# A two-layer hybrid decoder step: layer begins and tail reordered, the S5 tables cut in pieces, other buffers for the last residuals

### Which function is being tuned?

```python
h = rmsnorm(x, norm_g)
p = jnp.einsum('btd,de->bte', h, w_in).astype(f32)
qa, fa, ia, za, qb, kb, vb, zb, rb, uc, zc = jnp.split(p, _split_points(), axis=-1)
o_a, s_hg_new = gated_recurrence(q_a, k_a, ia, log_f, s_hg)            # chunkwise, 6 heads
o_a = head_rmsnorm(o_a, hg_norm_g) * jax.nn.silu(za)
o_b, s_gla_new = gated_recurrence(qb * B_DK ** -0.5, kb, vb, log_g, s_gla)
o_b = head_rmsnorm(o_b, gla_norm_g) * jax.nn.silu(zb)
y_c, s_re_new, s_im_new = s5_ssm(uc, A_re, A_im, B_re, B_im, C_re, C_im, D, log_dt, s_re, s_im)
y_c = jax.nn.gelu(y_c)
y_c = y_c * jax.nn.sigmoid(y_c @ w_glu + b_glu)
o_c = y_c * jax.nn.silu(zc)
out = jnp.einsum('bte,ed->btd', concatenate([o_a, o_b, o_c]), w_out)
return x + out, s_hg_new, s_gla_new, s_re_new, s_im_new
# after layer 2: y_prompt = rmsnorm(yp, final_norm_g), y_sample = rmsnorm(ys, final_norm_g)
```

### What does the change do?

The tensor, scalar and vector programs reorder the bubble iteration (i = NP) so that the projections of the next layer's first pair come ahead of the x transposes and of the S5 gate. Each layer's last S5 block has its output and gelu at the end of its own iteration, its gelu written into E1. The last tiles' residuals go into xin and hT[0] (XR). The second layer's samples are finished in the first half of their last iteration. The first half of the first layer's Gp moves from iteration -1 to 0, the second layer's Cm is made in six pieces spread over iteration NP + 1, and some weight loads and stores move. The core of the diff:

```diff
-        y4 = oc[:, :, :].rearrange("p a b -> p (a b)").rearrange("p (r k x) -> p r k x", r=4, k=2)
+        y4_ = oc[:, :, :].rearrange("p a b -> p (a b)").rearrange("p (r k x) -> p r k x", r=4, k=2)
+
+        y4 = lambda Q: E1[:, 0:512].bitcast(BF16).rearrange("p (r k x) -> p r k x", r=4, k=2) if Q % 4 == 3 else y4_
...
+        XR = lambda T: (xin[:, :], hT[0][:, :, :].rearrange("p k t -> p (k t)").bitcast(F32))[T % 2] if T >= NTOT - 2 else xr[T % 2][:, :]
+        LDR = lambda T: ("ldr%d" % (2 + T % 2), 16) if T >= NTOT - 2 else ("ldr%d" % (T % 2), 16 * (T // 2 + 1))
...
@@ TensorE program
+                Qg = Qo if i != NP else None
                 G = [i - pos(NP * l) for l in range(NL)]
-                if Qo is not None:
+                if Qo is not None and Qo % 4 < 3:
...
+                if G[1] == TAIL[1]:
+                    sample_out(1)
...
+                if i == NP:
+                    x_transposes(2 * P2)
+                    s5_glu(Qo, 0)
+                    s5_glu(Qo, 1)
                 if P0 is not None:
                     out_H(2 * P0 + 1)
                     out_G(2 * P0 + 1)
+                if P0 is not None and P0 % NP == NP - 1:
+                    s5_out(P0 // 2, 0)
+                    s5_out(P0 // 2, 1)
...
+                if i == NP:
+                    x_transposes(2 * P2 + 1)
...
-                    elif G[l] == TAIL[l]:
-                        sample_out(l)
+                if G[0] == TAIL[0]:
+                    sample_out(0)
...
@@ ScalarE program
+                if G[1] == TAIL[1]:
+                    sample_mT(1)
+                    square_y(2 * (Pm2 - 1), NTOT)
+                    square_y(2 * (Pm2 - 1) + 1, NTOT)
...
+                    lnexp_set()
+                    tables_mag(0)
+                if i == NP:
+                    tables_sin(1)
+                    square_x(2 * P2)
+                if last:
+                    square_o(2 * P0 + 1)
+                    a.preload_act_table_set("gelu_apprx_tanh_and_others")
+                    gelu(P0 // 2, 0)
+                    gelu(P0 // 2, 1)
+                    move_mix(2 * P0)
+                else:
+                    lnexp_set()
...
+                if i == NP:
+                    move_hT(2 * P2)
+                    silu_set()
+                    tanh_glu(Qo, 0)
+                    tanh_glu(Qo, 1)
+                    square_x(2 * P2 + 1)
+                    lnexp_set()
+                    tables_mag(1)
...
@@ VectorE program
-                    tables_G(0, 0)
+                if i == NP:
+                    tables_lb(1)
                 if Pm1 is not None and P0 is None:
                     mix(2 * Pm1 + 1)
                 if i == NP:
-                    tables_lb(1)
                     tables_EF(1)
+                    sample_mix(0)
+                    scans(P1)
+                    s5_gate(Qo, 0)
+                    s5_gate(Qo, 1)
+                    tables_bias(1)
+                    scale_win(1, 2)
+                if G[1] == TAIL[1]:
+                    sample_mix(1)
+                    sample_res(1)
+                    final(2 * (Pm2 - 1))
                 if P0 is not None:
                     qk_tilde(P0)
                     state_decay(P0)
...
-                    if G[l] == 0 and l:
+                    if G[l] == 0:
...
+                if last:
+                    s5_scan(Qi)
...
+                    if G[l] == 7:
+                        sample_gate(l)
+                        for m in range(2):
+                            sample_norm(l, m)
...
+                if last:
+                    if P0 < NP:
+                        scale_win(1, 0)
+                    reduce_o(2 * P0 + 1)
...
                 if i == NP:
+                    tables_F(1)
                     tables_B(1)
+                    sample_res(0)
...
@@ GpSimd program
-            def tables_C(l):
+            def tables_C(l, k0, ri):
...
+                if i == NP + 1:
+                    tables_C(1, 0, 0)
+                    tables_C(1, 0, 1)
...
+                    elif G[l] == 7:
+                        for m in range(2):
+                            p.wait_ge(*dve_s.at("ms%d" % m, l))
+                            power(ssm[0:96, 5 + m:6 + m], ssm[0:96, 3 + m:4 + m], 64).then_inc(*pool_s.up("rs%d" % m))
...
+                if i == NP - 1:
+                    weights_in(1, 2)
...
@@ SyncE program (DMA queue)
+                if T < NTOT - 2:
+                    sp.wait_ge(s["sty%d" % (T % 2)], 16 * (T // 2))
+                else:
+
+                    sp.wait_ge(s["xs"], NTOT)
+                    sp.wait_ge(s["T2"], NTOT - 2)
+                sp.dma_start(out=XR(T), in_=(y0 if l else xp)[(T % NT) * 128:(T % NT + 1) * 128, :]).then_inc(s[LDR(T)[0]], 16)
 
...
-                    y_store(2 * Pm3)
-                if Pm2 is not None:
-                    r_load(2 * Pm2)
                 for l in range(NL):
                     if G[l] == TAIL[l]:
                         sp.wait_ge(s["X"], 4 * l + 4)
                         head_in(l, 0)
                         head_in(l, 1)
                         sp.dma_start(out=sx, in_=(y0s if l else xsm)[:, :]).then_inc(s["ld_xs"], 16)
+                if Pm1 is not None and Pm1 % 2:
+                    y_back(Pm1 // 2)
+                if Pm2 == NP * NL - 2:
+                    r_load(NTOT - 2)
+                    r_load(NTOT - 1)
+                Pm3 = pair_at(i - 3)
+                if Pm3 is not None:
+                    y_store(2 * Pm3)
+                if Pm2 is not None and Pm2 < NP * NL - 1:
+                    r_load(2 * Pm2)
...
-                if P0 is not None and P0 % NP == NP - 1:
-                    l = P0 // NP
+                if Pm1 is not None and Pm1 % NP == NP - 1:
+                    l = Pm1 // NP
```

More of the change, by code:

```diff
@@ L285, in build @@
         dve_p = Steps(s["dve_p"], ["dl", "c", "grid", "F", "pow", "Gp", "Tm"])
-        pool_p = Steps(s["pool_p"], ["Cm"])
+        pool_p = Steps(s["pool_p"], ["Cm%d" % j for j in range(6)])
         pe_p = Steps(s["pe_p"], ["Bm0", "Bm1", "Bm2", "Bm3", "Tm0", "Tm1", "Tm2", "Tm3"])
@@ L662, in tensor_program @@
                     k_transposes(2 * P0 + 1)
-                if P2 is not None:
+                if P2 is not None and i != NP:
                     x_transposes(2 * P2)
@@ L666, in tensor_program @@
                     blocks_FA(P1)
-                if Qo is not None:
-                    s5_glu(Qo, 0)
+                if Qg is not None:
+                    s5_glu(Qg, 0)
                 if P0 is not None:
@@ L963, in scalar_program @@
                 Qo = Pm1 // 2 if Pm1 is not None and Pm1 % 2 else None
+                Qg = Qo if i != NP else None
                 G = [i - pos(NP * l) for l in range(NL)]
-                if Qo is not None:
+                last = P0 is not None and P0 % NP == NP - 1
+                if Qo is not None and Qo % 4 < 3:
                     a.preload_act_table_set("gelu_apprx_tanh_and_others")
@@ L1007, in scalar_program @@
                         move_T(2 * P0 + 1, n)
[L1008 to L1013, removed]
+                if Qg is not None:
+                    tanh_glu(Qg, 1)
+                if G[1] == TAIL[1]:
+                    sample_sq2(1)
+                if P2 is not None and i != NP:
                     square_x(2 * P2 + 1)
@@ L1030, in scalar_program @@
                     log_g(P1)
-                if P0 is not None:
+                if i == NP:
[6 more added lines that the diff above has]
+                    tables_mag(1)
+                if P0 is not None and not last:
                     move_mix(2 * P0)
@@ L1036, in scalar_program @@
                         sample_hT(l)
-                if P2 is not None and i > -2:
+                if P2 is not None and i not in (-2, NP):
                     move_hT(2 * P2 + 1)
                 nx = NTOT if P2 is None else 2 * P2 + 2
-                if Pm2 is not None and Pm2 >= NP:
+                if Pm2 is not None and Pm2 >= NP and not last:
                     square_y(2 * Pm2, nx)
@@ L1043, in scalar_program @@
                     exps(P1)
+                if i == NP:
+                    move_hT(2 * P2 + 1)
                 for l in range(NL):
@@ L1054, in scalar_program @@
                         move_tables(l)
[L1055 to L1058, removed]
+                if G[0] == TAIL[0]:
+                    sample_mT(0)
         def vector_program(v):
@@ L1559, in vector_program @@
                         sample_read(l, 8)
-                if Qi is not None:
+                if Qi is not None and not last:
                     s5_scan(Qi)
+                if last:
+                    if P0 < NP:
+                        scale_win(1, 0)
+                    reduce_o(2 * P0 + 1)
                 if Pm2 is not None:
@@ L1568, in vector_program @@
                         sample_read(l, 9)
-                if P1 is not None:
+                if P1 is not None and i != NP:
```

(53 more changed lines are left out.)

74 lines of the change are left out of this document (35 added, 39 removed).

### What does the profiler show before the change?

The page is one execution under the profiler, slowest core; times in us unless marked ns, Lnnn a source line. Parts: engine busy times, 40 slices in busy tenths (PEclk is TensorE's granted clock), DMA queues, the critical chain, the costliest instruction groups (busy, mean ns, idle before and its releaser), DMA issues.

```text
span 1085.6 us, 20693 instructions; the slowest of 8 cores (1073.4 to 1085.6 us)
## 1 busy us (share of the span) xinstructions
PE 750.7 (69%) x6513; PEld 483.4 (45%) x6566; DVE 707.8 (65%) x1198; ACT 522.2 (48%) x937; POOL 409.1 (38%) x378
## 2 busy tenths in 40 slices
PE   0546687988868887765345988798849687866152
PEld 0424465655554555434222646555527364634121
DVE  5587657563877686767386776756586859677433
ACT  2534656664736373533361565664554637362212
POOL 3284322211276227632065212321265724660200
PEclk9876879998989898977687979799988889897666
DMA  9960100204142303394702251201224311421023
GB/s 168 180 115 20 27 25 23 69 15 128 45 125 64 115 24 109 106 196 67 183 16 66 62 124 40 90 11 44 92 74 120 95 59 30 125 71 40 17 83 118
DMA packets 69801, 86.39 MB, mean 80 GB/s; under 512 B 44480, under 2 KB 49632, under 8 KB 69184
## 3 DMA queue, kind: packets, MB, share of 16 engines
q1 hardware_dynamic: 62288, 67.16, 20.9%
q0 software_dynamic: 7408, 17.90, 10.5%
HBM read 76.16 MB, written 22.57 MB: 91 GB/s over the span
## 4 chain that ended last, share of the span: by engine, by line
PE 43%; DVE 22%; issue 14%; DMA 9%; ACT 6%; SPq 3%; POOL 2%; DVEq 1%; ACTq 0%; POOLq 0%
PE pA L359 16%; PE pA L385 9%; PE pR L539 4%; DMA win<-w_in 3%; DMA xin<-y 2%; DMA xin<-xp 2%; DVE xr L1071 2%; PE pR L424 2%; DVE win L1077 1%; DVE m L1068 1%; DVE ob L1410 1%; DVE attH L1068 1%; PE pA L557 1%; PE pA L628 1%; DVE SGp L1068 1%
## 5 line engine op out<-in xcount | busy, mean ns | idle before, releaser
L359 PE MATMUL pA<-hT,win 128*128 128x256 bf16 (+2 forms) x1792 | 241.7, 300 | 23.2 <-ACT qs L718 11.1
L359 PEld LDWEIGHTS pA<-hT,win 128*128 128x128 bf16 (+2 forms) x1792 | 204.9, 119 | 51.6 <-issue 28.7
L385 PE MATMUL pA<-win,hT 128*128 128x512 bf16 x738 | 186.7, 409 | 26.5 <-DVE xr L1071 15.5
L385 PEld LDWEIGHTS pA<-win,hT 128*128 128x128 bf16 x768 | 76.5, 104 | 120.3 <-issue 50.1
L1619 POOL TENSOR_SCALAR rs_h<-rs_h 128x12 f32<-128x12 f32 x32 | 26.2, 819 | 235.9 <-DVE rs_h L1315 235.9
L1619 POOL TENSOR_SCALAR rs_x<-rs_x 128x1 f32<-128x1 f32 x32 | 9.5, 298 | 253.2 <-ACT xs L718 253.2
L1620 POOL TENSOR_TENSOR rs_h<-rs_h,mhalf 128x12 f32<-128x12 f32 x32 | 81.1, 2535 | 4.8
L718 ACT ACTIVATE vv<-pA 128x512 bf16<-128x512 f32 x64 | 30.5, 489 | 78.2 <-PE pA L385 78.1
L718 ACT ACTIVATE qk<-pA 96x512 f32<-96x512 f32 x32 | 18.4, 588 | 100.0 <-PE pA L359 100.0
L424 PE MATMUL pR<-Gq,Gk 32*128 32x128 bf16 x192 | 19.5, 236 | 64.7 <-DVE attH L1068 59.2
L347 PE MATMUL pA<-cb_sb,xs 128*128 128x128 bf16 x256 | 22.2, 237 | 53.8 <-POOL xs L1701 53.8
(11 more groups left out here) (279 smaller groups left out, 1855.3 us busy)
## 6 DMA issues: line engine op xcount, KB each, us to landing
xin<-xp SPq DMA_DIRECT2D x16, 512.0 KB, 4.8
xr<-xp SPq DMA_DIRECT2D x16, 512.0 KB, 3.9
y<-xr SPq DMA_DIRECT2D x16, 512.0 KB, 5.1
xin<-y SPq DMA_DIRECT2D x16, 512.0 KB, 4.5
xr<-y SPq DMA_DIRECT2D x16, 512.0 KB, 3.6
yp<-xr SPq DMA_DIRECT2D x16, 512.0 KB, 2.9
win<-w_in POOLq DMA_DIRECT2D x4, 1536.0 KB, 20.9
wout<-w_out POOLq DMA_DIRECT2D x4, 1024.0 KB, 13.7
```

What stands on the lines that cost most here:

```text
L359: i = pe.matmul(A[a][0:w, b * 256:(b + 1) * 256], lhsT=win[:, k, c:c + w], rhs=hT[P % 2][:, k, :], start=(k == 0), stop=(k == 7))
L385: i = pe.matmul(A[a][:, :], lhsT=hT[P % 2][:, k, c * 128:(c + 1) * 128], rhs=win[:, k, C_IA + 512 * n:C_IA + 512 * n + 512], start=(k == 0 ...
```

### How long did it take before?

| what | value |
|---|---|
| time, median of 3 runs | 1087.11 us (1086.75 to 1087.85) |
| the profiled execution's own time | 1086.73 us |
| its span, slowest core | 1085.6 us |
| all cores | 1073.4 to 1085.6 us |
| busy in the span | PE 750.7, DVE 707.8, ACT 522.2, PEld 483.4, POOL 409.1 us |
| from 60 to 95 us | PE 13.55, DVE 33.01 us |
| from 150 to 490 us | PE 274.89, DVE 231.84 us; granted clock 0.91 |
| from 490 to 590 us, between the layers | PE 44.47, DVE 63.04 us; granted clock 0.71 |
| from 590 to 990 us | PE 313.77, DVE 280.31 us; granted clock 0.89 |
| from 990 to 1086 us, the tail | PE 41.38, DVE 37.73 us; granted clock 0.68 |

### What was expected?

No engine full; ordered waits bound the kernel, above all between the layers and in the tail. Tail 28 + between layers 16 + start 5 = 49 us, discounted to 46: 1041 us, 8 in 10 between 1025 and 1060.

### Faster or slower?

Faster: a run takes 5.8% less time than it did.

The changed kernel takes 1023.87 us (median of 4 runs, 1022.08 to 1025.84). Against the kernel before, run beside it, the ratio is 0.9418 (95% interval 0.9395 to 0.9441): faster by 5.8%, some 63 us. Some executions on all 8 cores are some per cent longer, with a lower granted clock on one half of the chip (one of the four of the kernel before, 1130.0 us); ratios and differences here leave those out.

What follows compares the result with a forecast made beforehand.

Steps and rivals of the forecast that it cites:

- The tail: Behind the last projection matmuls (995 to 1085.6 us): earlier S5 return, then unchanged steps, ending near 1057, 28 us earlier.
- the stretch between the layers: About 494 to 587 us: projections not waiting for x and scans ahead of the gate fill most VectorE idle, 16 us.
- the start: Two products of the first half of Gp leave the path to the first scans, coming back partly into idle: 5 us.
- The discount of 3 us: Taken off the summed 49 us, giving 46, because each stretch may uncover its next wait.
- The return of the last S5 block: In the tail: its transfers start near 1008 instead of 1020.11 with scan, gelu and normalisation earlier, 12 us.
- The sample projection of 6 us leaves this path: In the tail: the 6 us sample projection would no longer stand on the path to the end.
- The output projections of four tiles: In the tail: 64 matmuls taking about 20 us, at the 9.6 us that 32 of them took.
- The end: Last part of the tail: residual, square, root, scaling and store, 9 us.
- the last two residuals: In the tail: the last two residual tiles no longer wait for a store and a reload, 4.95 and 3.56 us.
- The way to slower: GpSimd table pieces add about 30 us to second layer's first iteration, sample-head waits eat most gain: 1093 us; slower 0.03.

### Why was the prediction wrong on the size, and on what makes it?

The forecast was a gain of 46 us (49 before a discount of 3); measured were 63 on the slowest core and 61 on the mean of the 8 cores. The tail, 28 us in the forecast, came out at 28.8; the stretch between the layers was put at 16 us and is worth 25 (32.4 up to the second layer's first product, less 7.4 given back in the iteration behind it); the start was put at 5 and is worth 7 (10.9 less 3.7 given back). The discount of 3 us for waits that each stretch may uncover was not needed: what came back is already taken off these three numbers. No one piece makes the gain; the two largest measured are an earlier weight load (13.6 us) and a table that GpSimd makes at another time (12.9 us).

**The step that failed: between the layers, "projections that no longer wait for x, and scans ahead of the gate, should fill most of this: I take 16 us".** It is wrong in size and in mechanism. With that order alone undone in the changed kernel the time was 1024.6 us against 1023.9, with the early last S5 block undone 1024.0, and with both undone 1025.9: up to some 5 us could hide in the noise, not 16. What the order would be worth with the weights still loaded late was not tried. The main causes of the gain there are two for which the forecast had no term, an earlier weight load (13.6 us) and a table (Cm) that GpSimd no longer makes beside VectorE in this stretch (12.9 us, with its effect on the next iteration):

- *DMA traffic.* The third chunk of the next layer's weights was issued at 502.82 us, just ahead of the x tile and the 16 return transfers. Loading it one iteration earlier, and nothing else, took 13.6 us off the kernel before: x landed in 7.2 us instead of 21.4 and the returns took 11.2 us to issue instead of 22.9. The Trainium skill, page "DMA: Bandwidth & Descriptors", section "Issuing engines are not separate DMA queues", says that transfers started by different engines run on the same 16 DMA engines and interleave; the traces agree.
- *SyncE's queue.* x and the return also stood behind the sample heads' stores, which waited for a norm at the end of VectorE's and GpSimd's iteration, and behind the state stores. Freeing them took a further 8.3 us off: 5.8 between the layers and 5.2 in the tail, less 2.3 given back in the second layer's first iteration.
- *VectorE beside GpSimd.* The prediction counted only VectorE's idle time (14.72 and 4.74 us) and took its busy time as fixed. It was not: of the 32 us by which the stretch shrank, 13 are busy time of the same 172 VectorE instructions. Beside the making of Cm four products took 2.49 us and take 0.90 now. With Cm put back between the layers the changed kernel took 1037.0 us, 12.9 more, of which 5.7 there and 5.1 in the next iteration, where VectorE then waited 7.53 us for a buffer that GpSimd clears behind Cm. The scaling of a weight chunk took 8.94 us beside Cm and takes 5.10 now; this is read from the traces and is not in the 12.9. The Trainium skill, page "SBUF — State Buffer", section "SBUF: two separate sides", calls the port pair that VectorE and GpSimd share "an exclusive lock, not a bandwidth split"; that fits the slowed rows here, which do not show the port itself.
- *The sample leg.* The product, output projection and residual of the 16 decode samples took 8.7 us between the B tables and the next layer's first product (578.3 to 587.0); the residual alone is left there, 1.3 us. This is read from the two traces and was not tried alone.

Of the 32.4 us, runs show 23: 11.5 by the load, 5.8 by the queue and 5.7 by Cm.

**The start, 5 us forecast.** Right in its mechanism, too small: the first half of Gp was moved from ahead of the first scans to the next iteration, and put back alone it cost 7.2 us. The forecast read this work from 69.35 to 78.6 us, but it begins one product earlier, at 67.87, and took 10.8 us. And only 3.7 us came back, a third and not half, as the work takes 6.8 us in its new place, where GpSimd makes no table beside it.

**The tail, 28 us forecast, 28.8 measured.** The total is near by luck in part: errors in it cancel.

- The return of the last S5 block starts 12.7 us earlier, as forecast (12), which gave it to an earlier scan, gelu and normalisation. Half of it comes with the heads' norm early and the state stores later, which alone in the kernel before brought it 6.3 us forward. The early scan and gelu bring 4.1 us, and these buy nothing: with the last S5 block late again the tail was the same 87.5 us, since VectorE gets to the gate no earlier.
- "The sample projection of 6 us leaves this path" did not happen. It left its place between the output projections, but stands ahead of the gate's matmuls now and is still on the chain with 5.38 us. That made the way from the return's start to the first output projection 24.1 us where 19.7 were added up.
- The output projections of four tiles took 15.6 us (995.92 to 1011.49), not 20. Twenty was twice the 9.6 us of the first two tiles, of which the first matmuls ran at a lower granted clock (0.59 from 1039.8 to 1046). The last two tiles ran at a granted clock of 1.00 before as after, in 6.9 us.
- The end, 9 us in the forecast, took 9.4.
- That the last two residuals no longer wait for a store and a reload was right: with the old buffers put back alone the kernel took 7.6 us more. With the sample leg's old place put back alone it took 5.5 more.

On the means of the 8 cores the tail's pieces are 5.2 us by the freed queue, 8.8 by the other buffers for the last two residuals and 6.6 by the sample leg's new place; the other 8 of its 28.8 us are not assigned by any run.

**The way to slower.** GpSimd's pieces of Cm were to cost some 30 us in the second layer's first iteration. All that this iteration grew by is 7.4 us, and with Cm made in one go ahead of it it grew more, by 12.5, since the clearing of Gp then waits for Cm. The 7.4 us are not the pieces alone: 2.3 came with the queue's part by itself, and TensorE's granted clock there was 0.90 instead of 1.00.

The pieces measured one at a time (Gp half, weight load, queue with norm, Cm, buffers, sample leg in the tail) add up to 7.2 + 13.6 + 8.3 + 12.9 + 7.6 + 5.5 = 55 us of 63. Two of them were measured on the kernel before and four on the changed one, so they need not add up, and their joint uncertainty is about as large as the 8 us that remain.

### What carries over to other kernels?

When an engine waits for a small transfer, ask first what else is on the DMA engines and what stands ahead of it in its queue: here a large weight load issued 3 us ahead of the small transfers cost 13.6 us, and with it out of the way the order of the compute was worth nothing that the runs resolve. Do not price a stretch by idle time alone where VectorE and GpSimd are busy together: here moving the work of one shortened the other's. And where several waits were removed at once, undo each alone and then together before one is named the cause: the most visible part of this change, the order between the layers, was worth nothing measurable once the rest was in place.

### What did the runs show of the hardware?

- Sixteen transfers of 16 KB took 22.9 us to issue from SyncE's queue beside a weight load that held 63.4% of the DMA engines, 11.2 us with that load issued 16 us earlier, and 10.5 us in the tail, with no load beside them. So in this kernel busy DMA engines held back the issuing queue too, and not only the landing.
- GpSimd's Cm operations slowed VectorE's float32 products: 2.49 us for four in the changed kernel with Cm put back beside them, 0.90 without. VectorE's bfloat16 scaling with one tensor input was slower beside them too, as the traces show it (8.94 against 5.10 us for eight, 0.63 for the one begun ahead of them).
- Thirty-two output matmuls of one shape took 9.6 us where they followed a wait, the first eight at 0.42 us each, and 6.9 us, 0.21 each, where they followed other matmuls; the granted clock was 0.59 in the first 6.2 us of the former and 1.00 in the latter.
